# Starting the latent stage without waiting for the cleared expert rows; zero rows of queries and keys by DMA

## The chip, the cores and the metric

One core of one Trainium2 chip runs the whole program. The metric is the device time of one execution in microseconds. The kernel before was run three times; a further execution was profiled.

## The reference

Two transformer blocks over 512 tokens of width 1024, in float32. The first block projects `x` by `w_in` and mixes with three kinds of attention:

```python
def hybrid_mixer(x, w_in, w_out, ...):
    h = x @ w_in
    h_a, h_b, h_c = jnp.split(h, [A_COLS, A_COLS + B_COLS], axis=-1)
    o_a = swa_sink_mixer(h_a, sink, bias_a)      # stage A
    o_b = dilated_mixer(h_b, bias_b)             # stage B
    o_c = mla_mixer(h_c, q_norm_g, kv_norm_g, w_uq, w_ukv, cos, sin)   # stage C
    return jnp.concatenate([o_a, o_b, o_c], axis=-1) @ w_out           # stage O
```

Stage C is attention over latents: 416 columns of `h` per token are a query latent (256), a key and value latent (128) and a rotary part (32). The latents are normed by their root mean square, projected up by `w_uq` and `w_ukv` to 8 heads (query and key of 64 + 32 = 96, value of 64), and a causal softmax attention follows:

```python
    q = (rms_norm(c_q, q_norm_g) @ w_uq).reshape(Bsz, T, C_HEADS, C_NOPE + C_ROPE)
    kv = (rms_norm(c_kv, kv_norm_g) @ w_ukv).reshape(Bsz, T, C_HEADS, C_NOPE + C_V)
    ...
    s = (jnp.einsum('bqhd,bkhd->bhqk', qn, k_nope)
         + jnp.einsum('bqhd,bkd->bhqk', qr, k_rope)).astype(jnp.float32) * scale
```

A layer norm and a mixture of 32 experts (two per token) follow. The second block has two more mixing layers, cross attention and convolutional feed-forward layers; the change does not touch it.

## The kernel before, in words

The program is one list of stages, and each engine has its own function for each stage (`scalar_b`, `vector_c`, ...). The stages follow each other as A, B, C, O, route, experts (moe), combine, and then the second block. Each engine runs its list in order; semaphores tie them. An event's name stands for a count of a semaphore: `.then_inc(*SCALAR.up("C", "lat", b, j))` signals it and `wait_ge(*after(...))` waits for it. `end(stage, engine)` notes the engine's present count and `meet(e, stage)` waits for all four engines' counts of that stage. It covers compute, not transfers.

Weights stream through two buffers `raw` that SP fills (`load`, L403); ScalarE rounds each to a high half (`scalar_split`, L417) and VectorE makes the low half (L422). A projection is three matmuls per tile (high by high, low by high, high by low: L349 to L351). Stage C's 416 columns come in two pieces of weights, both split ahead of time during attention B, so TensorE goes over the four token blocks with the first piece and over the four again with the second.

`lat` holds the latents by token. ScalarE copies even blocks out of the banks (L538) and squares all of them (L1348), VectorE copies odd blocks (L546), takes the roots (L1414, L583 to L592) and scales (L1420). TensorE transposes `lat` (L1303), both engines copy it to `latT`, and for each block TensorE makes keys, values and queries from `latT` and the plain weights (L345), VectorE applies the rotation, TensorE transposes the heads (L1325), and `turned_heads` copies them to `qC` and `kC` (ScalarE L1388 for heads 0 to 3, VectorE L1456 for heads 4 to 7). These two tiles are 128 partitions high, but a head has only 96 rows; the scores use all 128, so partitions 96 to 127 must be zero. Two memsets on POOL (L1292, L1293) see to it.

The experts' rows live in DRAM: `rows_in` (`x_dram`, 47 blocks of 64 rows of 1024) takes the tokens sorted by expert, `rows_out` (`y_dram`) the results. Both have rows that no token fills, so they are cleared ahead of time in stage B: POOL issues two transfers (L1210) out of a zero strip of stage B's queries, `nothing = qB[HD:, 0, :]`, 64 partitions by 2 KB, broadcast to 12,032 KB and 3,840 KB. They signal `cleared`. Stage C's tiles lie over stage B's in on-chip memory, and the strip lies where `qC` will be. `lat`, `latT`, `vC` and the token tiles lie elsewhere. In the kernel before, POOL, ScalarE and VectorE all wait for `cleared` between stages B and C. TensorE does not; its path is `tensor_linear` for C behind attention B.

POOL's queue in this part: the two clearing transfers, the wait, `meet` for B, two memsets, and then stage O's vectors (L1485), which wait for stage C's end.

Of the kernel before, what the change touches and what calls it, by code (L numbers as in the profile page):

```python
# [15 lines left out]
P = 128  # L16
T, D = 512, 1024
# [9 lines left out]
C_HEADS, C_NOPE, C_ROPE, C_V, Q_LORA, KV_LORA = 8, 64, 32, 64, 256, 128  # L27
C_QK = C_NOPE + C_ROPE
# [210 lines left out]
def build(nc, I, OFF, COL, out):  # L239
    ctx = ExitStack()  # L240
    with ctx:
# [5 lines left out]
        def landing(name):  # L247
            return tally_of(sem(name + "_landed"), 16)

        def tally_of(s, step):  # L250
            tallies_all.append(Tally(s, step, marks))
            return tallies_all[-1]

        def after(*event):
            if counting[0]:
                return marks.get(event, (TENSOR.sem, 1))
            return marks[event]

        TENSOR, VECTOR, SCALAR, GPSIMD = (tally_of(sem(n + "_done"), 1) for n in ("pe", "dve", "act", "pool"))
# [5 lines left out]
        BIAS_A, BIAS_0, BIAS_B, T5_VECTORS = (landing(n) for n in ("bias_a", "bias_0", "bias_b", "t5_vectors"))  # L265
        T5_COPIES = landing("t5_copies")
        NEAR_IN, T5_IN = ([landing(f"{n}{i}") for i in range(2)] for n in ("near", "t5_"))
        WR_IN, CLEAR = landing("w_route"), landing("cleared")
        SCATTER = [landing(f"scattered{i}") for i in range(8)]
        PICK = [landing(f"picked{i}") for i in range(8)]  # L270
        LOADED_OVER = landing("loaded_over")
# [756 lines left out]
        for n in range(NB):  # L1028
            k0 = max(n - 1, 0)
            for h in range(A_HEADS):  # L1030
# [3 lines left out]
                                 v=[vA[:, b, lo:lo + HD] for b in range(k0, n + 1)], place=(h * HD, HD)))  # L1034
# [163 lines left out]
        x_dram = nc.dram_tensor("rows_in", (N_SLOT_BLOCKS * ROWS, D), F32, kind="Internal").ap()  # L1198
        y_dram = nc.dram_tensor("rows_out", (N_SLOT_BLOCKS * ROWS, D), F32, kind="Internal").ap()

        def gpsimd_b(g):
            meet(g, "A")
            pairs = qB.rearrange("p (i two) t -> p i two t", two=2)
            g.memset(pairs[HD:, :, 0, :], 0.0).then_inc(*GPSIMD.up())
            g.memset(pairs[0:HD, :, 1, :], 0.0).then_inc(*GPSIMD.up("B", "zero"))
            own(g, GPSIMD)
            g.wait_ge(*after("B", "out", 4, 3))
            nothing = qB[HD:, 0, :].unsqueeze(1)
            for rows_of, nb in ((x_dram, N_SLOT_BLOCKS), (y_dram[N_EXPERTS * ROWS:, :], N_OVER)):
                g.dma_start(rows_of.rearrange("(p b) (h d) -> p (b h) d", p=HD, d=T),  # L1210
                            nothing.to_broadcast([HD, nb * D // T, T])).then_inc(*CLEAR.up("cleared"))
            g.wait_ge(*after("cleared"))
            end("B", "pool")

        def tensor_b(pe):
# [16 lines left out]
        def scalar_b(a):  # L1232
            def empty(a, t, o):
                if o == 0 and t < B_GROUPS:
                    scalar_queries(a, "B", t, o, *queries_b(t, o))
                elif o % 2 == 0:
                    scalar_out(a, "B", t, o, empty_b(t, o))
            scalar_linear(a, "B", empty)
            scalar_attend(a, attB, lambda a, i: scalar_biased(a, attB, i), follows="C")
            end("B", "act")  # L1240
            meet(a, "B")
            a.wait_ge(*after("cleared"))

        def vector_b(v):
            def empty(v, t, o):
                if o == 1 and t < B_GROUPS:
                    vector_queries(v, "B", t, o, *queries_b(t, o))
                elif o % 2 == 1:
                    vector_out(v, "B", t, o, empty_b(t, o))
            vector_linear(v, "B", empty)  # L1250
            v.wait_ge(*after("bias 0"))
            v.wait_ge(*after("bias B"))
            vector_attend(v, attB, lambda v, i: vector_biased(v, attB, i, biases_b[i]),
                          lambda v, n: vector_head_out(v, attB, n, invB, y[:, n, 256:512], HD), follows="C")
            end("B", "dve")
            meet(v, "B")
            v.wait_ge(*after("cleared"))

# [3 lines left out]
        qC = mem.tile("qC", [P, C_HEADS, T])  # L1264
        kC = mem.tile("kC", [P, C_HEADS, T])
# [17 lines left out]
        for n in range(NB):  # L1283
            w = (n + 1) * P
            for h in range(C_HEADS):
                jobs.append(dict(scores=[(w, [(qC[:, h, n * P:w], kC[:, h, 0:w])])],
                                 v=[vC[:, b, h * C_V:(h + 1) * C_V] for b in range(n + 1)], place=(h * C_V, C_V)))
        attC = Attention("C", jobs, probC, turnedC, C_HEADS, stC)

        def gpsimd_c(g):  # L1290
            meet(g, "B")
            g.memset(qC[C_QK:, :, :], 0.0).then_inc(*GPSIMD.up())  # L1292
            g.memset(kC[C_QK:, :, :], 0.0).then_inc(*GPSIMD.up("C", "zero"))  # L1293
            end("C", "pool")

        def tensor_c(pe):
# [47 lines left out]
        def scalar_c(a):  # L1344
            def squares(b):
                a.wait_ge(*after("C", "out", 0, b))
                for j, (c0, n) in enumerate(latents):
                    own(a, SCALAR).activation(sqC[:, 0:n], lat[:, b, c0:c0 + n], ACT.Square,  # L1348
                                              accum_out=msC[:, b, j:j + 1]).then_inc(*SCALAR.up("C", "square", b, j))

            def empty(a, t, o):
                if o % 2 == 0:
                    scalar_out(a, "C", t, o, lat[:, o, :])
                squares(o)
                if o == 1:
                    scalar_root(a, "C 0", msC[:, 0:2, :].rearrange("p b j -> p (b j)"))
            a.activation(tableC[:, :], ones[:, 0:1], ACT.Sqrt).then_inc(*SCALAR.up())
            scalar_linear(a, "C", empty)
            scalar_root(a, "C 2", msC[:, 2:4, :].rearrange("p b j -> p (b j)"))
            a.wait_ge(*after("C 2", "root"))  # L1360
            for j, (c0, n) in enumerate(latents):
                a.activation(lat[:, 2, c0:c0 + n], lat[:, 2, c0:c0 + n], ACT.Copy,
                             scale=msC[:, 2, j:j + 1]).then_inc(*SCALAR.up("C", "lat", 2, j))
            for k in (0, 2):
                a.wait_ge(*after("C", "turned", k))
                a.activation(latT[:, k, :], banks.of("C", "turned", k)[:, :], ACT.Copy,
                             scale=col("mla_q", k) if k < 2 else col("mla_kv")).then_inc(*SCALAR.up("C", "latT", k))

            def out_of_banks(b):
                qt = q_tok[b % 2]  # L1370
                for c0 in (0, 512):
                    h0 = c0 // 128
                    a.wait_ge(*after("C", "k out", b, c0))
                    kv = banks.of("C", "kv", b, c0)[:, :].rearrange("p (h d) -> p h d", h=4)
                    a.copy(vC[:, b, h0 * C_V:(h0 + 4) * C_V].rearrange("p (h d) -> p h d", h=4),
                           kv[:, :, C_NOPE:]).then_inc(*SCALAR.up("C", "v out", b, c0))
                if b >= 2:
                    a.wait_ge(*after("C", "head", b - 2, 1, 4))
                for c0 in (0, 384):
                    a.wait_ge(*after("C", "q", b, c0))  # L1380
                    a.activation(qt[:, c0 // 96:c0 // 96 + 4, :],
                                 banks.of("C", "q", b, c0)[:, 0:384].rearrange("p (h d) -> p h d", h=4),
                                 ACT.Copy, scale=C_QK ** -0.5).then_inc(*SCALAR.up("C", "q out", b, c0))

            def turned_heads(b):
                for side, dst in enumerate((qC, kC)):
                    a.wait_ge(*after("C", "head", b, side, 0))
                    a.copy(dst[0:C_QK, 0:4, b * P:(b + 1) * P], banks.of("C", "head", b, side, 0)[0:C_QK, :].rearrange(  # L1388
                        "p (h t) -> p h t", h=4)).then_inc(*SCALAR.up("C", "headT", b, side, 0))
            out_of_banks(0)  # L1390
            for b in range(1, NB):
                out_of_banks(b)
                turned_heads(b - 1)
            turned_heads(NB - 1)
            scalar_attend(a, attC, lambda a, i: scalar_biased(a, attC, i), follows="O")
            end("C", "act")
            meet(a, "C")
# [11 lines left out]
        def vector_c(v):  # L1409
# [41 lines left out]
                vector_rotate(v, qt[:, :, C_NOPE:], qt[:, :, C_NOPE:], b, C_HEADS, "C", "k_tok", b)  # L1451

            def turned_heads(b):
                for side, dst in enumerate((qC, kC)):
                    v.wait_ge(*after("C", "head", b, side, 4))
                    v.tensor_copy(dst[0:C_QK, 4:8, b * P:(b + 1) * P], banks.of("C", "head", b, side, 4)[0:C_QK, :].rearrange(  # L1456
                        "p (h t) -> p h t", h=4)).then_inc(*VECTOR.up("C", "headT", b, side, 4))
# [646 lines left out]
        for n in range(NB):  # L2104
            for h in range(E_Q):
                lo, q = HD * (h // 4), qT_gq[:, h, n * P:(n + 1) * P]
                jobs.append(dict(scores=[(T, [(q, kT_gq.hi[:, h // 4, :]), (q, kT_gq.lo[:, h // 4, :])])],
                                 v=[va[:, b, lo:lo + HD] for b in range(NB)], place=(h * HD, HD)))
# [140 lines left out]
        for n in range(NB):  # L2249
            for w in range(2):  # L2250
                k0, k1 = (0, n + 1) if w == 0 else (n, NB)
                for h in range(M_HEADS):
# [3 lines left out]
                                     v=[vm[:, b, h * P:(h + 1) * P] for b in range(k0, k1)], place=(h * P, P)))  # L2256
# [982 lines left out]
```

## Time and profile before

| | us |
|---|---|
| median of three runs | 2546.38 |
| lowest, highest | 2539.43, 2548.18 |
| profiled execution, its own time | 2548.09 |
| its span, first to last instruction | 2546.3 |
| TensorE matmuls busy | 2256.4 (89%) |
| VectorE busy | 1361.6 (53%) |
| ScalarE busy | 1050.7 (41%) |
| POOL busy | 176.0 (7%) |
| mean granted TensorE clock | 0.940 of full |

The span is shorter than the execution's own time by 1.8 us, which lies before the first and behind the last instruction. A busy share is an average over stages with different limits. Times of single instructions are counted from the span's start. A number in brackets behind a row of a timeline is the idle time of the engine in front of it, and the arrow points to what ended it. "PEclk" is the granted clock of TensorE as a share of 2.4 GHz, so 0.50 is 1.2 GHz. PE is TensorE, DVE is VectorE, ACT is ScalarE, SPq the queue of transfers that SP issues.

### The profile page before, as it was taken

The numbers are of one execution on the slowest core, as the hardware profiler recorded it, in microseconds if no ns is written. First come the engines' busy times: TensorE is split into PE (matmuls) and PEld (weight loads), VectorE is DVE, ScalarE is ACT, GpSimd is POOL, SyncE is SP. The second block draws the span as 40 slices with busy tenths as digits, with TensorE's granted clock in tenths as the row PEclk, the third lists the DMA queues.
The fourth block names the chain that finished last, engine by engine and source line by source line (L and its number), as shares of the span: only waits on it lengthen the run. The fifth ranks groups of instructions, "written<-read, shape, count | busy, mean of one in ns | idle before, by whom it ended". The sixth has DMA issues, their size and how long they took to land.

```text
span 2546.3 us, 29041 instructions
## 1 busy us (share of the span) xinstructions
PE 2256.4 (89%) x11240; PEld 1820.6 (72%) x11240; DVE 1361.6 (53%) x2323; ACT 1050.7 (41%) x1658; POOL 176.0 (7%) x171
## 2 busy tenths in 40 slices
PE   7899788399884799979899999998997798999999
PEld 5788667355442688878678887877886687788877
DVE  1425363588775474475555553356557555555533
ACT  2324252277664344354443332244335444433322
POOL 2100100201102010210000001022000000000100
PEclk8799899599997899989999999999988999999999
DMA  7327411799997211102223332241110131233222
GB/s 234 117 93 169 108 67 38 295 337 376 380 382 258 65 38 34 67 17 100 67 66 99 99 96 86 99 141 40 57 50 1 67 100 54 79 99 100 99 87 79
DMA packets 137919, 308.23 MB, mean 121 GB/s; under 512 B 16643, under 2 KB 84227, under 8 KB 124815
## 3 DMA queue, kind: packets, MB, share of 16 engines
q1 hardware_dynamic: 118384, 242.32, 27.2%
q0 software_dynamic: 19392, 63.98, 8.3%
q8 instruction: 93, 1.52, 0.2%
q14 instruction: 50, 0.41, 0.1%
HBM read 275.25 MB, written 38.33 MB: 123 GB/s over the span
## 4 chain that ended last, share of the span: by engine, by line
PE 54%; DVE 8%; ACT 3%; issue 3%; DMA 0%; POOL 0%; DVEq 0%; POOLq 0%; ACTq 0%
PE bank L349 15%; PE bank L351 15%; PE bank L350 15%; PE bank L345 5%; PE bank L789 1%; PE bank L558 1%; ACT w_hi L512 1%; DVE prob_df L857 1%; DVE w_lo L422 0%; DVE prob_na L857 0%; ACT w_hi L417 0%; ACT prob_na L868 0%; DVE w_lo L519 0%; DMA y<-rows_out,dest 0%; DVE st_ca L874 0%
## 5 line engine op out<-in xcount | busy, mean ns | idle before, releaser
L422 DVE TENSOR_TENSOR w_lo<-raw,w_hi 128x2048 fp32r<-128x2048 f32 (+1 forms) x107 | 248.0, 2317 | 396.2 <-ACT w_hi L417 396.2
L417 ACT CAST w_hi<-raw 128x2048 fp32r<-128x2048 f32 (+1 forms) x107 | 202.7, 1894 | 413.5 <-PE bank L351 413.5
L349 PE MATMUL bank<-hT_hi,w_hi 128*128 128x512 f32 x888 | 349.1, 393 | 0.1
L350 PE MATMUL bank<-hT_lo,w_hi 128*128 128x512 f32 x888 | 348.0, 392 | 0.0
L351 PE MATMUL bank<-hT_hi,w_lo 128*128 128x512 f32 x888 | 348.0, 392 | 0.0
L349 PE MATMUL bank<-w_hi,hT_hi 128*128 128x512 f32 (+4 forms) x832 | 304.2, 366 | 11.3 <-DVE hT_lo L576 4.5
L350 PE MATMUL bank<-w_lo,hT_hi 128*128 128x512 f32 (+4 forms) x832 | 302.1, 363 | 0.0
L351 PE MATMUL bank<-w_hi,hT_lo 128*128 128x512 f32 (+4 forms) x832 | 301.7, 363 | 0.0
L349 PEld LDWEIGHTS bank<-hT_hi,w_hi 128*128 128x128 f32 x888 | 168.4, 190 | 36.7 <-issue 2.0
L350 PEld LDWEIGHTS bank<-hT_lo,w_hi 128*128 128x128 f32 x888 | 168.4, 190 | 35.2
L351 PEld LDWEIGHTS bank<-hT_hi,w_lo 128*128 128x128 f32 x888 | 168.1, 189 | 35.4
L349 PEld LDWEIGHTS bank<-w_hi,hT_hi 128*128 128x128 f32 x832 | 159.4, 192 | 36.6 <-DVE hT_lo L576 5.1
L351 PEld LDWEIGHTS bank<-w_hi,hT_lo 128*128 128x128 f32 x832 | 159.0, 191 | 23.6
L350 PEld LDWEIGHTS bank<-w_lo,hT_hi 128*128 128x128 f32 x832 | 159.3, 192 | 23.0
L1826 DVE TENSOR_TENSOR gate_up_lo<-gate_up,gate_up_hi 128x2048 fp32r<-128x2048 f32 x64 | 146.5, 2292 | 53.9 <-ACT gate_up_hi L1819 52.4
L349 PE MATMUL bank<-w_hi,hk_hi 128*128 128x512 f32 x352 | 138.2, 393 | 7.5 <-DVE conv L2701 5.9
L1819 ACT CAST gate_up_hi<-gate_up 128x2048 fp32r<-128x2048 f32 x64 | 122.0, 1908 | 47.1 <-DMA gate_up<-in_w_experts 24.1
L351 PE MATMUL bank<-w_hi,hk_lo 128*128 128x512 f32 x352 | 137.6, 391 | 0.0
L350 PE MATMUL bank<-w_lo,hk_hi 128*128 128x512 f32 x352 | 137.6, 391 | 0.0
L345 PE MATMUL bank<-down,hidT 128*64 128x512 f32 x256 | 117.6, 603 | 19.5 <-DMA down<-in_w_experts 11.1
L2652 ACT ACTIVATE conv<-bank,cols 128x512 f32<-128x512 f32 x88 | 68.3, 777 | 115.6 <-PE bank L351 115.6
L1785 PE MATMUL bank<-gate_up_hi,xgT 128*128 128x512 f32 x256 | 105.7, 413 | 4.5 <-DVE xgT L1882 4.5
(602 smaller groups left out, 3810.3 us busy)
## 6 DMA issues: line engine op xcount, KB each, us to landing
gate_up<-in_w_experts SPq DMA_DIRECT2D x64, 1024.0 KB, 26.3
raw<-in_ffn_w_up SPq DMA_DIRECT2D x88, 512.0 KB, 4.5
down<-in_w_experts SPq DMA_DIRECT2D x32, 1024.0 KB, 27.7
raw<-in_ffn_w_down SPq DMA_DIRECT2D x22, 1024.0 KB, 4.8
rows_in<-qB POOLq DMA_DIRECT2D x1, 12032.0 KB, 65.0
raw<-in_ev_w_in SPq DMA_DIRECT2D x10, 1024.0 KB, 5.0
xg<-rows_in POOLq DMA_DIRECT2D x32, 256.0 KB, 8.7
rows_out<-yo POOLq DMA_DIRECT2D x32, 256.0 KB, 6.5
```

What stands on the lines that cost most here:

```text
L345: ins = pe.matmul(dst, w, m, start=(i == 0), stop=(i == len(pairs) - 1))
L349: pe.matmul(dst, w[0], m[0], start=start, stop=False)
L350: pe.matmul(dst, w[0], m[1], start=False, stop=False)
L351: return pe.matmul(dst, w[1], m[0], start=False, stop=stop)
L417: a.copy(h.hi[:, 0:n], raws[i % N_RAW][:, 0:n]).then_inc(*SCALAR.up("w hi", i))
L422: v.tensor_tensor(h.lo[:, 0:n], raws[i % N_RAW][:, 0:n], h.hi[:, 0:n].bitcast(F32), ALU.subtract).then_inc(*VECTOR.up("w lo", i))
L512: a.copy(halves_of(i).hi[:, c], raws[i % N_RAW][:, c]).then_inc(*SCALAR.up("w hi part", i, c.start))
L558: ins = pe.transpose(bank[:, b * P:(b + 1) * P], src(b, k), ident)
L1785: pe.matmul(bank[:, :], rows_of, hi[:, k, :], start=(h + k == 0), stop=False)
L1819: a.copy(gu_hi[(2 * j + h) % N_HI][:, :], gu_raw[j % N_RING][:, h * GU // 2:(h + 1) * GU // 2]).then_inc(*z.S.up(z.tag, "gu hi", j, h))
L1826: v.tensor_tensor(gu_lo[j % N_RING][:, c], gu_raw[j % N_RING][:, c], gu_hi[(2 * j + h) % N_HI][:, :].bitcast(F32), ALU.subtract).then_inc( ...
L2652: a.activation(z.conv[i][j][:, :], banks.of(up, t, o)[:, :], ACT.Identity, bias=col(f"convb{l}", ch), scale=col(f"conv{l}_1", ch)).then_in ...
```

## The change

ScalarE and VectorE no longer wait for `cleared` at the end of stage B, nor does POOL there. Each waits for it at the later place where the strip is overwritten: POOL at the start of stage C, ScalarE and VectorE in `turned_heads`, once per token block. The two memsets are replaced by two transfers on POOL's queue, each 32 partitions by 16 KB (512 KB), which copy the first 128 rows of the cleared `x_dram` to partitions 96 to 127 of `qC` and of `kC`. They signal `("C", "zero")`, for which TensorE waits ahead of attention C, as before.

```diff
-        WR_IN, CLEAR = landing("w_route"), landing("cleared")
+        WR_IN, CLEAR, ZERO_IN = landing("w_route"), landing("cleared"), landing("zero")
@@ gpsimd_b
                             nothing.to_broadcast([HD, nb * D // T, T])).then_inc(*CLEAR.up("cleared"))
-            g.wait_ge(*after("cleared"))
             end("B", "pool")
@@ scalar_b
             meet(a, "B")
-            a.wait_ge(*after("cleared"))
@@ vector_b
             meet(v, "B")
-            v.wait_ge(*after("cleared"))
@@ gpsimd_c
             meet(g, "B")
-            g.memset(qC[C_QK:, :, :], 0.0).then_inc(*GPSIMD.up())
-            g.memset(kC[C_QK:, :, :], 0.0).then_inc(*GPSIMD.up("C", "zero"))
+            g.wait_ge(*after("cleared"))
+            spare = P - C_QK
+            for dst in (qC, kC):
+                g.dma_start(dst[C_QK:, :, :].rearrange("p h t -> p (h t)"),
+                            x_dram[0:spare * C_HEADS * T // D, :].rearrange("(p r) d -> p (r d)", p=spare)).then_inc(
+                                *ZERO_IN.up("C", "zero"))
@@ scalar_c
             def turned_heads(b):
+                a.wait_ge(*after("cleared"))
@@ vector_c
             def turned_heads(b):
+                v.wait_ge(*after("cleared"))
```

## Rows read from the trace of the kernel before

**Rows 1.** First piece of the chain that ended last: start, us, what.

```profile
796.35 0.54 DMA rows_out<-yo
```

**Rows 2.** Waits, 262 to 300 us: total idle, times, longest.

```profile
ACT L1357 <- DMA rows_out<-qB: 25.3, 1, 25.3
DVE lat L546 <- DMA rows_out<-qB: 20.7, 1, 20.7
...
PE bank L1303 <- ACT lat L1362: 15.6, 1, 15.6
```

**Rows 3.** Timeline of TensorE: start, us, what, idle before it.

```profile
276.24 0.35 PE L351 MATMUL bank<-w_hi,hT_lo 128*128 128x416 f32 x1
...
283.04 0.35 PE L351 MATMUL bank<-w_hi,hT_lo 128*128 128x416 f32 x1
298.94 2.79 PE L1303 MATMUL bank<-const,lat 128*128 128x128 f32 x12 [15.55 <-ACT lat L1362]
302.71 11.00 PE L345 MATMUL bank<-raw,latT 128*128 128x512 f32 x24 [0.98 <-ACT latT L1366]
313.55 1.04 PE L1325 MATMUL bank<-const,q_tok 128*96 128x128 f32 x8
...
315.29 4.46 PE L345 MATMUL bank<-raw,latT 128*128 128x512 f32 x12
...
330.80 0.91 PE L345 MATMUL bank<-kC,qC 128*128 128x128 f32 x6 [1.08 <-DVE kC L1456]
```

**Rows 4.** Timeline of POOL.

```profile
205.53 1.05 POOL L1210 DMA_DIRECT2D rows_out<-qB  x1
286.40 3.51 POOL L1292 MEMSET qC<- 32x4096 f32 x1 [79.83 <-DMA rows_out<-qB]
289.85 3.51 POOL L1293 MEMSET kC<- 32x4096 f32 x1
```

**Rows 5.** DMA issues of the whole program: KB each, median us to landing.

```profile
xg<-rows_in POOLq DMA_DIRECT2D x32, 256.0 KB, 8.7
...
rows_out<-qB POOLq DMA_DIRECT2D x1, 3840.0 KB, 80.8
...
biasA<-bias_copies POOLq DMA_DIRECT2D x1, 512.0 KB, 6.9
```

**Rows 6.** Timeline of VectorE.

```profile
265.44 0.42 DVE L891 TENSOR_TENSOR y<-bank,invB 128x256 f32<-128x256 f32 x1
286.57 0.59 DVE L546 COPY lat<-bank 128x416 f32<-128x416 f32 x1 [20.71 <-DMA rows_out<-qB]
290.50 2.89 DVE L1414 TENSOR_SCALAR msC<-msC 128x2 f32<-128x2 f32 x2 [3.34 <-ACT sqC L1348]
...
294.69 0.59 DVE L546 COPY lat<-bank 128x416 f32<-128x416 f32 x1
...
296.42 0.24 DVE L1414 TENSOR_SCALAR msC<-msC 128x2 f32<-128x2 f32 x2 [0.22 <-ACT sqC L1348]
```

**Rows 7.** Timeline of ScalarE.

```profile
286.44 1.28 ACT L1357 ACT_TABLE_LOAD   x1 [25.26 <-DMA rows_out<-qB]
```

**Rows 8.** Waits of SP's queue, 230 to 470 us.

```profile
SPq L403 <- PE bank L1325: 73.8, 1, 73.8
...
SPq L1577 <- PE bank L351: 47.7, 1, 47.7
```

**Rows 9.** Timeline of SP's queue.

```profile
255.59 0.34 SPq L403 DMA_DIRECT2D raw<-in_w_ukv  x1
```

**Rows 10.** Stretches: length, busy of PE, PEld, DVE, ACT, POOL; PEclk; DMA share, GB/s.

```profile
303.00:307.00 4.00, 4.00 (x6) 1.63 (x6) 0.89 (x3) 0.41 (x2) 0.00 (x0) 0.50 0.00 0
307.00:311.00 4.00, 4.00 (x13) 2.12 (x12) 1.74 (x9) 1.31 (x3) 0.00 (x0) 0.99 0.00 0
1288.80:1293.30 4.50, 0.05 (x1) 0.00 (x0) 2.34 (x8) 3.15 (x5) 0.00 (x0) 1.00 0.00 0
1293.30:1300.00 6.70, 6.50 (x37) 6.16 (x38) 4.61 (x7) 5.14 (x9) 0.00 (x0) 0.75 0.01 2
```

## The prediction

> **What bounds the kernel now.** I read the page first, to see which engine is busy: TensorE most of the span, with weak slices, one of them at about 290 us, where its granted clock also falls. The chain that ended last can't judge that place: its pieces begin at 796.35 us [rows 1], with nothing before it. So I read the order of work from the waits and the timelines.
>
> The waits from 262 to 300 us show the stall at the entry of stage C [rows 2]: ScalarE idle 25.3 us and VectorE 20.7 us, both until the transfer `rows_out<-qB` landed, the second half of the clearing; then TensorE idle 15.6 us for `lat`. TensorE did not wait for the clearing itself: it ran the latents' projection meanwhile. Its timeline [rows 3] shows that block 0's sum was complete after the matmul at 276.24 (0.35 us long: 276.59), block 3's after the one at 283.04 (283.39), and that nothing followed until the transposes of `lat` at 298.94. From there TensorE runs on almost without a gap to the first scores of attention C at 330.80. The reader is to see that the other two engines set the time between 283.39 and 298.94 and TensorE the time behind it.
>
> Why they were late stands on POOL's timeline [rows 4] and in the DMA issues [rows 5]: the second clearing transfer is issued at 205.53 and takes 80.8 us to land, which is 286.33. VectorE had finished stage B at 265.44 + 0.42 = 265.86 [rows 6]; its next operation begins at 286.57. ScalarE begins at 286.44, with a table load of 1.28 us [rows 7].
>
> **The change part by part.**
>
> *The wait taken away.* ScalarE and VectorE may begin stage C at about 266. The table load (1.28 us) [rows 7] then lies in front of the first sum, at no cost; uncovered, it would cost its 1.28 us. Next, each engine waits for sums. Blocks finish 2.27 us apart (283.04 − 276.24, over three). Block 1 is summed at 278.86. Its copy and squares take at most 1.73 us, the time from the copy at 294.69 to the operations behind the last squares at 296.42 [rows 6]; its roots take at most 2.52 us, the time from there to the transposes at 298.94. By this longest count they are done at 283.11, before block 3's sum at 283.39. So the first two blocks are hidden behind TensorE; if they weren't, each late microsecond would come through whole.
>
> What is left on the path begins at block 3's sum. In the trace, VectorE's copy of block 3 starts at 294.69 [rows 6] and TensorE's transposes at 298.94 [rows 3]: 4.25 us with copy, squares, roots and scaling, all of it after the memsets had ended, so undisturbed. I put 0.05 us between the sum and the copy, an estimate, from 0 to 0.2. The transposes then begin at 283.39 + 0.05 + 4.25 = 287.69, **11.25 us earlier**. Bounds: 4.25 + 0.2 gives 11.1; ScalarE arriving earlier at block 3's squares could save 0.1, giving 11.4.
>
> *The memsets taken away.* Two on POOL, 3.51 us each, from 286.40 to 293.36 [rows 4]. They were off POOL's own path, but VectorE's pair of two-element operations at 290.50 took 2.89 us and the same pair took 0.24 us at 296.42 [rows 6]: held 2.65 us, until the second memset ended. This is inside the stall that I have already counted, so it adds nothing to the 11.25. It matters for what replaces them. In the new order the roots of blocks 2 and 3 fall at 285.2 to 287.7, and memsets issued at 286.4 would lie on them: by the row a hold of up to one memset, 3.5 us, or two, 7.0. The DMA avoids that, if its own work on POOL doesn't hold VectorE: cost 0, bounds 0 to 1.05, POOL's issue time at 205.53 [rows 4].
>
> *The two zero transfers.* Queued on POOL behind its wait for the clearing, nothing else behind them until stage O's vectors, which wait for stage C's end. Each is 512 KB (32 partitions by 16 KB). Row `biasA`, also 512 KB on POOL's queue, took 6.9 us; `xg`, half the size, 8.7 us in the busy expert stage [rows 5]. Two one after the other take at most about twice the larger rate, 2 × 2 × 8.7 = 35 us, and more likely 14: landing at 286.5 + 14 = about 300. Attention C needs them at 330.80 − 11.25 = 319.55. In the likely case the slack is 19 us and the cost 0; at the pessimistic end, 321.5, it is 2 us. I take 0, as `biasA` is the nearest row.
> The Trainium skill (SBUF — State Buffer, "SBUF: two separate sides") speaks against a transfer issued by GpSimd here: while VectorE holds the port pair that the two share, GpSimd cannot write the transfer's descriptors, so the transfer starts late. The held pair of operations shows that lock from the other side; whether it delays these transfers no row before shows. By the rule the sum would lose nothing until the slack was used up; it is the mechanism named beside the second rival.
>
> *The waits added.* One on `cleared` ahead of each block's turned heads, four each on ScalarE and VectorE. The first is reached by the time block 0's head transposes come, at 313.55 [rows 3], now about 302.3; the clearing lands at 286.33 (nothing ahead of it changes). All pass at once. Behind them stand the copies into `qC` and `kC`, and TensorE behind those. I take 0, at most 8 × 0.1 = 0.8 if each is dear and none is covered.
>
> *Everything behind.* SP's next loads into `raw` wait for TensorE's head transposes (73.8 us) and the experts' weights for stage O's matmuls (47.7 us) [rows 8]. They hang on TensorE, not on a fixed moment, so they shift with it, and no row shows a fixed moment left behind stage C to give the time back to.
>
> *TensorE's clock.* At 303 to 307 us it runs at 0.50 (1.2 GHz), from 307 at 0.99 (2.4 GHz) [rows 10]; it had idled 15.55 us. Price of the low spell after the restart: the 12 transposes took 2.79 us where 8 took 1.04 at the upper level (12 would take about 1.5); 24 matmuls took 11.00 where 12 took 4.46 (24: 8.9) [rows 3]. Together 3.4 us. The new idle gap is 283.39 to 287.69, 4.3 us. The nearest row is the gap of 4.5 us before 1293.3: behind it the clock averages 0.75 over 6.7 us, so half of them, 3.35 us, ran low [rows 10]. So I expect the fall here too. The work behind the restart is the same as before (12 transposes, a short gap, 24 matmuls), so I leave the low spell at its length of about 8 us: term 0. Bounds: no low spell at all saves 3.4; one 2 us longer than seen costs 1.
>
> *Sum.* 11.25 + 0 + 0 − 0 ± 0 = 11.3 us. The profiled execution took 2548.09 us, so 2536.8 by its own time; it lies 1.7 us over the median of the three runs, 2546.38, and against that I get **2535.1 us, 0.44% faster**.
>
> **The rivals.**
>
> *The clock stays up.* The shorter gap of 4.3 us no longer drops it. For it: the gap is 11 us shorter, and a bit shorter than the one of 4.5 us. Against it: that one was enough. Gain 11.3 + 3.4 = 14.7, time 2531.7.
> The Trainium skill (TensorE: Matmul & The Clock Gate, "HAM oscillation — how this bites in real kernels") has even short waits between bursts of matmuls send the clock down each time, with each burst starting low; the trace agrees in the gap before 1293.3, and by the rule this rival fails.
>
> *The zero rows come late: slower.* Place: TensorE's wait for them before its first score. It decides once they land later than 319.55; it eats the whole gain at 330.8, 44 us after their issue. If they took as long as the second clearing transfer, 80.8 us [rows 5], they would land at 367.3 and the kernel would end 36.5 us later than before: 2582.9. Against it: that one was queued behind 12 MB of the first; these find POOL's queue empty.
> Descriptors starved by VectorE, the rule named above, would be its cause.
>
> *The wait hid another, or the gain is given back.* The weights `w_uq` and `w_ukv` could have been what the up-projections wait for. Against it: the later of the two loads was issued at 255.59 [rows 9] and would have to take 35.9 us to land after 302.71 − 11.25 = 291.46. Or the memsets' hold was all that mattered: gain 2.65, time 2543.7. Against it: both engines' idle time ended on the clearing [rows 2].
>
> **How the numbers follow.** Forecast 0.76, clock up 0.10, late zeros 0.03, little gained 0.11. The three runs spread over 2539.43 to 2548.18, 8.75 us, so about 0.3%, 7.6 us, is what can be told from no change. The forecast's gain stands 3.7 us over it, so I move a little of its chance to "same": faster 0.84, same 0.13, slower 0.03. Range: 2529 reaches below the clock rival with the runs' spread; 2541 takes in the worst clock, dear waits, the issue and a slow transfer (1 + 0.8 + 1.05 + 2, about 5 us) and a little spread.
>
> **What would show it.** Right: ScalarE's table load near 266; copies into `lat` spread from 276.6 to 283.5; the transposes near 287.7 with 4.3 us idle before them; no memset on POOL at 286; the first scores near 319.5. Wrong: TensorE waiting on a DMA into `kC`; VectorE or ScalarE waiting on `rows_out<-qB` at the turned heads; small VectorE operations stretched near 286 to 288 by POOL's issue; later waits that grow by what this stage lost.

## The result, and the profile after

The changed kernel takes 2526.87 us in the median of 20 runs (2521.80 to 2537.93), the kernel before 2539.82 in 20 runs (2530.45 to 2548.18). The ratio is 0.9952, with a 95% interval of 0.9940 to 0.9965: 0.48% or about 12.2 us faster (8.9 to 15.2). The forecast gain was 11.3 us. The forecast time, 2535.1, and the low end of its range, 2529, both lie above the measured one: three runs' median, 2546.38, stood for the kernel before, and 20 runs put it 6.6 us lower.

The profiled execution has a span of 2520.7 us, 25.6 less than the one before. That is more than the change brought, as the experiments show.

The waits of the changed kernel from 255 to 300 us (total idle, times, longest), which answer to [rows 2]:

```profile
POOL qC L1292 <- DVE msC L592: 80.4, 1, 80.4
DVE lat L546 <- PE bank L351: 14.5, 2, 13.1
ACT lat L538 <- PE bank L351: 9.2, 1, 9.2
...
ACT L1358 <- DVE y L891: 4.7, 1, 4.7
...
PE bank L1304 <- ACT lat L1363: 4.3, 1, 4.3
```

Neither VectorE nor ScalarE waits for the clearing here; POOL still does (80.4 us, which ended when the clearing had landed), and only the two zero transfers hang on it. (The releaser that a line names is the view's guess: it puts a wait down to the event that came last.) VectorE and ScalarE now wait for TensorE's sums, and TensorE's idle time fell from 15.6 to 4.3 us.

TensorE's timeline, answering to [rows 3] (start, us, what, idle before):

```profile
281.74 0.35 PE L351 MATMUL bank<-w_hi,hT_lo 128*128 128x416 f32 x1
...
286.39 2.79 PE L1304 MATMUL bank<-const,lat 128*128 128x128 f32 x12 [4.31 <-ACT lat L1363]
290.32 11.28 PE L345 MATMUL bank<-raw,latT 128*128 128x512 f32 x24 [1.13 <-ACT latT L1367]
...
318.75 0.91 PE L345 MATMUL bank<-kC,qC 128*128 128x128 f32 x6 [1.08 <-DVE kC L1459]
```

From the projection's last matmul to the first scores it is 37.01 us (318.75 − 281.74), before it was 47.76: 10.75 us less, 11.24 of them ahead of the transposes (15.55 − 4.31), with 0.5 lost behind.

POOL's timeline, and the two transfers in the DMA issues (KB, us to landing), where two memsets stood in [rows 4]:

```profile
285.59 0.52 POOL L1292 DMA_DIRECT2D qC<-rows_in  x1 [80.35 <-DVE msC L592]
286.10 0.52 POOL L1292 DMA_DIRECT2D kC<-rows_in  x1
```

```profile
qC<-rows_in POOLq DMA_DIRECT2D x1, 512.0 KB, 5.4
kC<-rows_in POOLq DMA_DIRECT2D x1, 512.0 KB, 7.3
```

They land at 291.0 and 293.4, 25 us ahead of the first scores. VectorE's and ScalarE's rows, answering to [rows 6] and [rows 7]:

```profile
282.19 0.59 DVE L546 COPY lat<-bank 128x416 f32<-128x416 f32 x1 [1.35 <-PE bank L351]
...
283.87 0.24 DVE L1416 TENSOR_SCALAR msC<-msC 128x2 f32<-128x2 f32 x2 [0.17 <-ACT sqC L1349]
...
285.39 0.55 DVE L1422 TENSOR_SCALAR lat<-lat,msC 128x256 f32<-128x256 f32 x2
```

```profile
264.63 1.28 ACT L1358 ACT_TABLE_LOAD   x1 [4.75 <-DVE y L891]
```

The last copy starts 0.10 us behind the end of its sum (281.74 + 0.35), the transposes 4.20 after it; the table load ends at 265.91, 9.4 us ahead of ScalarE's first copy into `lat` at 275.33.

### The profile page after: what moved, and what is told of

Same layout as the page of the kernel before. It is cut to its first block, busy times and chain, and to the rows that moved or that the text cites. A ratio compares the mean times of both kernels' runs of the same rounds, so it can differ in the third digit from the quotient of the medians.

```text
span 2520.7 us, 29048 instructions
## 1 busy us (share of the span) xinstructions
PE 2245.4 (89%) x11240; PEld 1812.2 (72%) x11240; DVE 1358.5 (54%) x2323; ACT 1051.0 (42%) x1658; POOL 169.2 (7%) x171
## 4 chain that ended last, share of the span: by engine, by line
PE 54%; DVE 9%; ACT 3%; issue 3%; DMA 0%; POOL 0%; DVEq 0%; POOLq 0%; ACTq 0%
PE bank L349 15%; PE bank L351 15%; PE bank L350 15%; PE bank L345 5%; PE bank L789 1%; PE bank L558 1%; ACT w_hi L512 1%; DVE prob_df L857 1%; DVE w_lo L422 0%; DVE prob_na L857 0%; ACT w_hi L417 0%; ACT prob_na L868 0%; DVE w_lo L519 0%; DMA rows<-rows_out,dest 0%; DVE r L2047 0%
```

## The experiments

In all of them, "stretch" is the time from the start of the projection's last matmul to the first scores, taken from the run's own timeline as above.

**1. The transfers alone.** The kernel before with the change in `gpsimd_c`; all three waits stay where they were.

```diff
-            g.memset(qC[C_QK:, :, :], 0.0).then_inc(*GPSIMD.up())
-            g.memset(kC[C_QK:, :, :], 0.0).then_inc(*GPSIMD.up("C", "zero"))
+            for dst in (qC, kC):
+                g.dma_start(dst[C_QK:, ...], x_dram[0:128, ...]).then_inc(*ZERO_IN.up("C", "zero"))   # shortened
```

> The kernel before with only the two memsets replaced by the two transfers; all waits stay. My theory (the wait for the clearing is the stall, the memsets cost only the hold inside it): VectorE's pair of two-element operations takes 0.24 us instead of 2.89, TensorE's idle gap ahead of the transposes shrinks from 15.55 to about 12.9 us, gain 2.65 us, a ratio of 0.999, which the times can't tell from 1. Rival (the memsets' hold was what mattered): a gain near the whole 11 us, ratio about 0.9955.

Measured: ratio 0.9992 (0.9970 to 1.0013). TensorE's timeline, and VectorE's pair of two-element operations:

```profile
294.17 2.79 PE L1306 MATMUL bank<-const,lat 128*128 128x128 f32 x12 [12.82 <-ACT lat L1365]
```

```profile
288.39 0.24 DVE L1417 TENSOR_SCALAR msC<-msC 128x2 f32<-128x2 f32 x2 [3.34 <-ACT sqC L1351]
```

The pair takes 0.24 us instead of 2.89. The gap is 12.82 us, 2.73 less than 15.55: the hold of 2.65 and hardly more. The rival (0.9955) lies outside the interval.

**2. The waits alone.** The changed kernel with the memsets kept, behind POOL's wait.

```diff
             g.wait_ge(*after("cleared"))
-            spare = P - C_QK
-            for dst in (qC, kC):
-                g.dma_start(...)   # shortened
+            g.memset(qC[C_QK:, :, :], 0.0).then_inc(*GPSIMD.up())
+            g.memset(kC[C_QK:, :, :], 0.0).then_inc(*GPSIMD.up("C", "zero"))
```

> The changed kernel with the two memsets kept on POOL, behind its wait for the clearing. My theory: the gap ahead of the transposes is between 4.3 us (if VectorE is done with its roots and scaling when the first memset begins) and 4.3 + 3.5 = 7.8 us (if one memset holds its last small operations), at the utmost 11.3 with two; gain 8 to 11 us, ratio 0.9957 to 0.997. Rival (the transfers themselves bring the gain): ratio 1.000. In the changed kernel's profile POOL is released at 285.6 and VectorE's last scaling runs from 285.39 to 285.94, so the two meet within fractions of a microsecond.

Measured: 2532.47 us, ratio 0.9971 (0.9951 to 0.9990). The gap was 10.55 us, above the 4.3 to 7.8 that I expected and within the 11.3 "at the utmost". TensorE, POOL and VectorE in its timelines:

```profile
293.87 2.79 PE L1301 MATMUL bank<-const,lat 128*128 128x128 f32 x12 [10.55 <-DVE lat L1419]
297.64 8.83 PE L345 MATMUL bank<-raw,latT 128*128 128x512 f32 x24 [0.98 <-ACT latT L1364]
...
323.62 0.91 PE L345 MATMUL bank<-kC,qC 128*128 128x128 f32 x6 [1.08 <-DVE kC L1456]
```

```profile
286.32 3.51 POOL L1290 MEMSET qC<- 32x4096 f32 x1 [79.83 <-DVE root L590]
289.77 3.51 POOL L1291 MEMSET kC<- 32x4096 f32 x1
```

```profile
286.62 7.00 DVE L1419 TENSOR_SCALAR lat<-lat,msC 128x256 f32<-128x256 f32 x2
```

VectorE's last scaling takes 0.55 us for the two operations in the changed kernel. Here it takes 7.00 (6.81 of it the first of the two operations) and ends at 293.62, behind both memsets (289.77 + 3.51 = 293.28): an operation that starts 0.3 us into the first is held through the second too. So moving the waits brings 11.2 us of gap, the memsets take 6.24 of them back (10.55 − 4.31), and the transfers are what saves that. Not all of the 6.24 arrived at the first scores in this execution: the stretch is 40.66 us, 3.7 to 3.9 longer than in the two profiles of the changed kernel (37.01, and 36.73 in experiment 6), because the 24 matmuls behind the restart took 8.83 us here and 11.28 and 10.86 there. Nor do the times of this kernel and the changed one stand apart: their intervals overlap (0.9951 to 0.9990, 0.9940 to 0.9965).

The Trainium skill (SBUF — State Buffer, "SBUF: two separate sides") has the port pair that VectorE and GpSimd share held exclusively for a whole instruction, with the loser fully blocked, where the VectorE operation is of a kind that needs the pair. The trace agrees that VectorE is blocked, 7.00 us against 0.55, and shows the block going on through a second instruction of GpSimd. In the same trace VectorE's operations of the roots inside the first memset (286.42, four columns wide) took 0.16 us as ever.

**3 and 4. A longer clearing, under both kernels.** A third transfer of 3840 KB behind the two, into rows that the experts' results overwrite later.

```diff
-            for rows_of, nb in ((x_dram, N_SLOT_BLOCKS), (y_dram[N_EXPERTS * ROWS:, :], N_OVER)):
+            for rows_of, nb in ((x_dram, N_SLOT_BLOCKS), (y_dram[N_EXPERTS * ROWS:, :], N_OVER),
+                                (y_dram[0:N_OVER * ROWS, :], N_OVER)):
```

> The kernel before, with a third clearing transfer of 3840 KB (rows of the results that are overwritten later). The second one's landing came about 18 us behind the first's, so the clearing should end about 18 us later, near 304. My theory: every microsecond of it goes through the waits of ScalarE and VectorE: gap ahead of the transposes 33 us, time +18 us, ratio 1.007. Rival (the clearing wait is not what bounds the entry): less than +3 us.

> The changed kernel with the same third clearing transfer. My theory: the clearing lands near 303.5, the first turned heads are reached near 302, the zero rows land near 311, TensorE's first scores are at 318.8: so the gap ahead of the transposes stays 4.3 us, at most 2 us are lost at the turned heads, and against the kernel before the ratio is 0.995 to 0.9965. Rival (the new waits only take the place of the old ones): most of the 18 us comes back, ratio about 1.002.

Measured: under the kernel before, ratio 1.0083 (1.0058 to 1.0108), about 21 us more, where 18 were expected and the rival had less than 3; under the changed one 0.9969 (0.9947 to 0.9990), not to be told from the 0.9952 of the changed kernel, and short of the rival's 1.002. TensorE's gap, before and changed:

```profile
318.06 2.79 PE L1303 MATMUL bank<-const,lat 128*128 128x128 f32 x12 [34.71 <-ACT lat L1362]
```

```profile
283.17 2.79 PE L1304 MATMUL bank<-const,lat 128*128 128x128 f32 x12 [4.31 <-ACT lat L1363]
```

The longer clearing went through the old waits whole, 19.2 us more gap (34.71 − 15.55), and left the new gap untouched. The new wait was reached too, on ScalarE (and 1.24 us of it on VectorE):

```profile
300.98 0.58 ACT L1390 COPY qC<-bank 96x512 f32<-96x512 f32 x1 [2.62 <-DMA rows_out<-qB]
```

It held ScalarE 2.6 us and nothing of it arrived at the first scores: the stretch is 36.48 us, no longer than the 37.01 and 36.73 without it. So the new waits have about 16.6 us of slack in the changed kernel (19.2 − 2.6), and the work behind absorbs at least 2.6 more. The changed kernel's own trace agrees: POOL was released at 285.59, and the first copy into `qC` that waits for the clearing starts 16.5 us later.

```profile
302.13 0.58 ACT L1390 COPY qC<-bank 96x512 f32<-96x512 f32 x1
```

**5 and 6. The two kernels unchanged, profiled once more.** No edit.

> The kernel before, unchanged, once more with a profile, to see how far two executions of one program differ and in which stages. My theory: stage C's gap is 15.5 us again within 0.1, and the spans differ by up to 10 us through the other stages, where the low clock falls on other work. Rival (the program repeats within 1 us everywhere, and the three runs known before the prediction were odd): all stages within 1 us.

> The changed kernel, unchanged, once more with a profile. My theory: the gap ahead of the transposes is 4.3 us again, the span is 2524 to 2530 us, longer than the 2520.7 of the first profile, since the 25.6 us between the first two profiles hold more than the change's 11.3. Rival: the span is within 2 us of 2520.7.

Measured: spans 2526.8 (before) and 2527.1 (changed). The gaps were 15.50 and 4.30 us. The same program before gave 2546.3 and now 2526.8, 19.5 us apart; these two profiles of the two kernels show no difference in the span at all. The gaps came as expected, and so did the span of the changed kernel; the two spans of the kernel before differ by twice the 10 us that I had allowed. Where the 19.5 lie is seen in six stretches with the same boundaries in the program (loads of `w_uq`, first scores, experts' weights, `od_w_in`, `od_w_out`; columns as in [rows 10]). The first profile of the kernel before:

```profile
0.00:236.55 236.55, 208.13 (x1032) 168.28 (x1033) 80.52 (x221) 70.44 (x147) 24.10 (x28) 0.90 0.50 146
236.55:330.80 94.25, 76.43 (x427) 61.33 (x425) 42.29 (x126) 33.80 (x73) 6.95 (x2) 0.89 0.52 121
330.80:441.28 110.48, 100.08 (x528) 79.84 (x528) 53.17 (x164) 42.83 (x107) 0.57 (x1) 0.95 0.15 49
441.28:1634.66 1193.38, 1032.92 (x4948) 798.26 (x4949) 700.10 (x1007) 539.84 (x768) 97.17 (x112) 0.93 0.44 157
1634.66:1861.40 226.74, 207.36 (x1209) 182.04 (x1208) 121.79 (x233) 96.10 (x167) 32.25 (x22) 0.94 0.24 81
```

The second profile of the same kernel:

```profile
0.00:232.17 232.17, 203.95 (x1032) 165.14 (x1033) 80.50 (x221) 70.15 (x147) 24.07 (x28) 0.92 0.51 149
232.17:324.20 92.03, 74.26 (x426) 60.44 (x425) 42.30 (x126) 33.78 (x73) 6.95 (x2) 0.91 0.53 124
324.20:431.47 107.27, 98.36 (x528) 78.78 (x528) 53.27 (x164) 42.93 (x107) 0.57 (x1) 0.97 0.16 51
431.47:1615.21 1183.74, 1023.62 (x4926) 790.64 (x4927) 698.08 (x1005) 537.32 (x766) 96.12 (x112) 0.94 0.44 159
1615.21:1837.91 222.70, 206.89 (x1213) 181.72 (x1211) 120.16 (x226) 95.72 (x162) 32.23 (x22) 0.95 0.24 82
```

Every one of the five stretches is shorter in the second (by 4.4, 2.2, 3.2, 9.6 and 4.0 us), the granted clock is higher in each, TensorE is busy for less time, and VectorE's and ScalarE's busy times hardly differ. The sixth stretch, to the end of the span, gives 4 us back (684.9 against 688.9). In stage C the difference is visible in single rows of the second profile:

```profile
294.51 2.79 PE L1303 MATMUL bank<-const,lat 128*128 128x128 f32 x12 [15.50 <-ACT lat L1362]
298.28 8.83 PE L345 MATMUL bank<-raw,latT 128*128 128x512 f32 x24 [0.97 <-ACT latT L1366]
```

The same 24 matmuls took 8.83 us where [rows 3] has 11.00: the clock came back sooner after the restart. So the stretch of this profile is 45.54 us, and against the second profile of the changed kernel (36.73) the change saves 8.81 us in it, where the first pair gave 10.75. How long the low clock lasts behind an idle gap differs from one execution to the next, and the higher granted clocks of the shorter stretches suggest that the same goes on elsewhere and makes the spread of the times; it was not followed gap by gap. In all eight profiles with an unfilled gap and the old order of transposes these took 2.79 us; the 24 matmuls took 8.83 behind the gaps of 15.50, 12.82 and 10.55 us, 11.00 and 11.55 behind those of 15.55 and 34.71, and 11.28, 10.86 and 10.90 behind the three of 4.3. What decides it in an execution, and whether the shorter gap has a part in it, was not tried.

**7. The idle gap filled.** The changed kernel with 19 matmuls that no result needs, between the projection and the transposes; the transposes overwrite the bank.

```diff
+            banks3 = [take(pe, ("C", "turned", k), ("C", "latT", k)) for k in range(3)]
+            for _ in range(19):
+                pe.matmul(banks3[0][:, :], hT.hi[:, 0, 0:P], hT.hi[:, 0, 0:T], start=True, stop=True)
             for b in range(NB):
                 pe.wait_ge(*after("C", "lat", b, 1))
             for k in range(3):
-                bank = take(pe, ("C", "turned", k), ("C", "latT", k))
+                bank = banks3[k]
```

> The changed kernel with 19 extra matmuls (128x512, about 0.216 us each, 4.1 us) on TensorE between the latents' projection and its transposes; they write a bank that the transposes then overwrite, and change no result. My theory of the price of the clock: TensorE is no longer idle for 4.3 us, so the clock stays at 2.4 GHz, the 12 transposes take about 1.5 us instead of 2.79, and from their start to the first scores it is about 29 us instead of 32.4: gain over the changed kernel 3.4 us, ratio to the kernel before about 0.994. Rival (the low spell costs nothing here, because VectorE and ScalarE set the pace behind the transposes): from the transposes to the first scores still 32 us.

Measured: 2521.91 us, ratio 0.9948 (0.9929 to 0.9967). TensorE's timeline:

```profile
280.97 4.51 PE L1301 MATMUL bank<-hT_hi 128*128 128x512 f32 x19
285.49 1.50 PE L1307 MATMUL bank<-const,lat 128*128 128x128 f32 x12
287.96 8.83 PE L345 MATMUL bank<-raw,latT 128*128 128x512 f32 x24 [0.98 <-ACT latT L1370]
...
313.95 0.91 PE L345 MATMUL bank<-kC,qC 128*128 128x128 f32 x6 [1.08 <-DVE kC L1462]
```

The transposes took 1.50 us instead of 2.79, the 24 matmuls 8.83 instead of 11.28, and the stretch is 33.17 us instead of 37.01 and 36.73. So the gap of 4.3 us did bring the clock down in the changed kernel, and the low spell behind it costs 3.6 to 3.8 us net of the filling, which overran the gap by 0.2. Of this, 1.3 us lie in the transposes; the rest rests on the 24 matmuls, which took 8.83 in all three profiles with the gap filled (experiments 7, 9 and 10) and 10.86 to 11.28 in all three with the gap of 4.3 left idle, though behind longer gaps 8.83 was seen unfilled too. The times alone can't tell this kernel from the changed one; its stretch can. In the changed kernel, the two stretches behind the sum (282.10 to 286.40 the gap, then the restart) read:

```profile
282.10:286.40 4.30, 0.01 (x1) 0.04 (x1) 3.13 (x14) 1.92 (x7) 0.81 (x2) 0.84 0.50 111
286.40:294.90 8.50, 7.37 (x18) 4.57 (x19) 1.94 (x6) 2.08 (x4) 0.22 (x1) 0.50 0.55 125
```

The Trainium skill (TensorE: Matmul & The Clock Gate, "HAM oscillation — how this bites in real kernels") has short waits between bursts of matmuls drop the clock each time; the clock of 0.50 behind the gap agrees.

**8. Blocks 0 and 1 transposed ahead.** The loop over blocks goes outside the loop over column groups, and VectorE scales blocks 0 and 1 before it copies block 3 (TensorE's part is shown).

```diff
-            for k in range(3):
-                bank = take(pe, ("C", "turned", k), ("C", "latT", k))
-                for b in range(NB):
-                    ins = pe.transpose(bank[:, b * P:(b + 1) * P], lat[:, b, k * P:(k + 1) * P], ident)
-                ins.then_inc(*TENSOR.up("C", "turned", k))
+            turned = [take(pe, ("C", "turned", k), ("C", "latT", k)) for k in range(3)]
+            for b in range(NB):
+                pe.wait_ge(*after("C", "lat", b, 1))
+                for k in range(3):
+                    ins = pe.transpose(turned[k][:, b * P:(b + 1) * P], lat[:, b, k * P:(k + 1) * P], ident)
+                    if b == NB - 1:
+                        ins.then_inc(*TENSOR.up("C", "turned", k))
```

> The changed kernel with the transposes ordered by block instead of by column group, and blocks 0 and 1 scaled right behind their roots. My theory: six of the twelve transposes are done ahead of the last roots, the first scores come about 1.4 us sooner (half of 2.79), and the idle stretch on TensorE is cut in two parts, which may spare the low clock or not: gain over the changed kernel 1.4 to 4 us, ratio to the kernel before 0.994 to 0.9955. Rival (the last block's chain copy, squares, roots, scaling, transpose, copy is all that counts): 0 to 0.5 us.

Measured: ratio 0.9958 (0.9942 to 0.9974), not to be told from the changed kernel. TensorE's timeline:

```profile
280.47 0.82 PE L1303 MATMUL bank<-const,lat 128*128 128x128 f32 x6
284.71 0.87 PE L1303 MATMUL bank<-const,lat 128*128 128x128 f32 x6 [3.42 <-ACT lat L1363]
286.92 11.74 PE L345 MATMUL bank<-raw,latT 128*128 128x512 f32 x24 [1.34 <-ACT latT L1367]
```

The stretch is 35.47 us, 1.3 to 1.5 us less than in the two profiles of the changed kernel, as forecast for the six transposes (1.4). The clock was not spared: it fell a little later, but it fell, and the 24 matmuls took 11.74.

**9. Both edits.** The loop of experiment 8, with 26 extra matmuls of 256 columns ahead of block 2's wait.

```diff
             for b in range(NB):
+                if b == 2:
+                    for _ in range(26):
+                        pe.matmul(turned[0][:, 2 * P:], hT.hi[:, 0, 0:P], hT.hi[:, 0, 0:2 * P], start=True, stop=True)
                 pe.wait_ge(*after("C", "lat", b, 1))
```

> The changed kernel with both edits: blocks 0 and 1 transposed ahead, and 26 extra matmuls of 256 columns (about 0.12 us each, 3.1 us) in the wait of 3.42 us behind them. My theory: the clock stays up and only six transposes (0.8 us) stand behind the last scaling: first scores about 32.3 us after the last sum of the projection, where the changed kernel takes 36.4 to 36.7 and the filled gap alone 33.0; ratio to the kernel before 0.994. Rival (the two edits don't add up): 33.0 us or more.

Measured: 2522.28 us, ratio 0.9934 (0.9910 to 0.9957). TensorE's timeline:

```profile
280.59 0.82 PE L1306 MATMUL bank<-const,lat 128*128 128x128 f32 x6
281.16 3.35 PE L1303 MATMUL bank<-hT_hi 128*128 128x256 f32 x26
284.83 0.88 PE L1306 MATMUL bank<-const,lat 128*128 128x128 f32 x6 [0.32 <-ACT lat L1366]
287.04 8.83 PE L345 MATMUL bank<-raw,latT 128*128 128x512 f32 x24 [1.34 <-ACT latT L1370]
```

The stretch is 32.57 us (32.2 from the end of the sum, where 32.3 was expected), 4.2 to 4.4 us under the changed kernel's two. The order by block still brings 0.6 us on top of the filling (33.17 − 32.57), less than the 1.3 to 1.5 that it brings alone: at the full clock six transposes take 0.82 us, at the low one 1.4 (half of 2.79). It has the shortest stretch of the profiles shown and the lowest ratio, though its interval overlaps those of experiment 7 and of the changed kernel.

**10. The same at three norms of the second block.** Experiment 7 with extra matmuls also where TensorE waits for a norm ahead of its transposes.

```diff
+                if k == 0:
+                    for _ in range(10 if r.stage == "r_od" else 8):
+                        pe.matmul(bank[:, 0:256], ident, const[:, 0:256], start=True, stop=True)
                     for b in range(r.nb):
                         pe.wait_ge(*after(r.stage, "xn", b))
```

> The kernel with the filled gap, and extra matmuls (8, 10 and 8 of 256 columns in float32, about 0.43 us each) also ahead of the transposes of three norms of the second block, where TensorE idles 4.5, 5.1 and 4.5 us. My theory: the clock stays up there too, the 32 transposes take 3.5 to 4 us instead of 5.2 to 6.4, each place gains 1.5 to 3 us, together 5 to 8 us beyond the filled gap alone: ratio to the kernel before 0.9915 to 0.993. Rival (the extra work delays the transposes, or VectorE's and ScalarE's copies set their pace anyway): ratio 0.9945 to 0.996.

Measured: ratio 0.9940 (0.9919 to 0.9962), between the two expectations (0.9915 to 0.993, and the rival's 0.9945 to 0.996), nearer the rival's, and not to be told from experiment 7. At the first of the three places its timeline reads (each extra matmul stands as two records)

```profile
1270.21 3.62 PE L665 MATMUL bank<-const 128*128 128x256 f32 x16
1274.95 3.69 PE L669 MATMUL bank<-const,r_ffn_xn 128*128 128x128 f32 x32 [1.11 <-ACT r_ffn_xn L627]
1279.42 0.47 PE L349 MATMUL bank<-hT_hi,w_hi 128*128 128x512 f32 x1 [0.79 <-DVE hT_lo L578]
```

where the kernel before, in its second profile, has

```profile
1280.73 5.35 PE L558 MATMUL bank<-const,r_ffn_xn 128*128 128x128 f32 x32 [4.53 <-ACT r_ffn_xn L627]
...
1285.99 0.47 PE L349 MATMUL bank<-hT_hi,w_hi 128*128 128x512 f32 x1
```

The transposes are 1.66 us faster, but the projection behind them then waits 0.79 for VectorE's `hT_lo`: from the start of the transposes to the first matmul of the projection it is 4.47 us against 5.26. A faster TensorE there runs into VectorE. From the last matmul ahead of the gap to the first behind the transposes, the three places take 9.4, 10.0 and 9.4 us where the second profile of the kernel before has 10.2, 11.4 and 10.6: 0.7 to 1.5 us each, not the 1.5 to 3 that I expected.

## Why the forecast gain held and the forecast time did not

*The wait taken away.* Right. Forecast gap 4.3 us, measured 4.31 and 4.30; forecast gain ahead of the transposes 11.25, measured 11.24. The last hundredths are luck: the copy started 0.10 us behind its sum, not 0.05, and the chain from it took 4.20, not 4.25. Experiments 3 and 4 show that this wait was the cause.

*The memsets.* Right that they add nothing in the kernel before beyond the hold (experiment 1: 2.73 us for 2.65), and right that the new order would have run into them. The true hold was near the upper bound of 7.0 us: 6.45 (7.00 − 0.55), of which 6.24 stood in the gap (experiment 2).

*The zero transfers.* Right at cost 0; they took 5.4 and 7.3 us where I had written 14 for both, and VectorE's small operations were not stretched beside their issue. The rival of late zero rows did not occur: VectorE was scaling at 285.39 to 285.94, while the first transfer was issued at 285.59, and it landed after 5.4 us all the same, so the late start that the prediction took from the Trainium skill cost nothing that shows here.

*The waits added.* Right at 0; experiment 4 gives them 2.6 us of idle time on ScalarE at a clearing 19 us longer, still without effect on the first scores.

*TensorE's clock.* The fall behind the shorter gap came as forecast, so the rival "the clock stays up" falls; experiment 7 prices the low spell at 3.6 to 3.8 us where I had 3.4. But I took its length as repeating, "term 0", with bounds of −3.4 and +1, from one execution. The second profile of the kernel before shows 2.2 us less for the same matmuls, and through this the change saved 10.75 us up to the first scores in one pair of profiles and 8.81 in the other.

*The step that failed* is the last of the sum: "against that I get 2535.1". The gain of 11.3 us is well sized within what can be told: measured 12.2 (8.9 to 15.2) on the whole program, and 8.8 to 10.8 up to the first scores. The base was not. I subtracted the gain from the median of three runs, 2546.38, although these spread over 8.75 us. The 20 runs have a median of 2539.82, 6.6 us lower. The sum on that base would have been 2528.5, 1.7 above the measured time. Even such a base is not exact: beside the experiments the same kernel had medians of 2539.88 (33 runs), 2535.43 (18) and 2541.21 (12), so the base is known to a few microseconds at best, and each ratio here is taken against the runs of the kernel before that were recorded with it. The range, 2529 to 2541, held the bounds of the change's terms and below them 2.7 us for the runs' spread (2531.7 − 2529), less than half of the base's error. How far single executions lie apart is seen in the two profiles of the unchanged kernel, 19.5 us (experiment 5). The 25.6 us between the first two profiles mislead in the same way, as 11 of them lie in stage C and the rest in stages that the change does not touch.

*The chances.* "Faster", by more than the 0.3% that can be told from no change, had 0.84 and came true, at 0.48%. Of the rivals, "the clock stays up" (0.10) fell with the 2.79 us of the transposes, "late zeros" (0.03) did not occur, and "little gained" (0.11) fell with experiments 1 and 3 and with TensorE's wait for `latT` alone, 1.13 us, ahead of the up-projections.

## What to carry to other kernels

When an engine idles until a transfer lands, find which tile really needs the transfer to be over and move the wait to its first writer; a longer transfer under both versions then shows whether the new place has slack. A memset on POOL that is harmless in a stall can land on VectorE's short chain once the stall is gone, so price the neighbours of a wait in the new order, not in the old. A gain computed from rows can be good to a tenth of a microsecond while the forecast time is off by the error of a median of three runs: give the base its own range.

## What the runs showed of the hardware that I had not expected

VectorE was held through two memsets in a row, 7.00 us, with no entry between them: 6.81 of it are one operation. Matmuls whose results are thrown away, put into an idle gap of 4.3 us on TensorE, kept the granted clock at 1.00 and shortened the way to the first scores by more than 3.5 us net. One unchanged program had spans of 2546.3 and 2526.8 us, with a granted clock of 0.940 and 0.945, and the same 24 matmuls behind an idle gap of 15.5 us took 11.00 in one and 8.83 in the other.
